# Hybrid decoder layer: the mixer's first loads, norms, weight splits and modulation sums placed anew

## The edit

- The seven small loads ahead of everything (c, the norm gains, columns of b_ada) are issued on ScalarE's queue instead of SyncE's.
- x tiles 2 to 7 are loaded by one transfer of 3 MB into the rows buffer after the fourth modulation sum, instead of one by one through two buffers; their squares are summed in one stretch on ScalarE with one rstd for the six, and VectorE scales the six in a row.
- In the first stage the transposes, modulations and copies of the next pair are placed ahead of the matmuls of the present pair or in their middle; VectorE takes three of the four early sums ahead of the first norm.
- The splits of groups 1 and 3 are placed one pair or unit earlier; the VectorE parts of units 14 and 16 are placed after the work of units 15 and 17 that does not depend on them.
- The late sums are taken in the order of the columns, one unit earlier in most places; the spreads over TensorE (a sum's rows added and laid out by a matmul with ones) and their takers move, the last one behind the last low unit; a y transpose of the u units is placed differently.

```diff
         def tile_of(cols, i):
             return cols[:, i // 2, :, (i % 2) * P:(i % 2 + 1) * P]
-        xa = [work[:, 0:D], work[:, D:2 * D]]
         hT = [stage[:, :].rearrange("p (k t) -> p k t", k=KT), work[:, 2 * D:3 * D].rearrange("p (k t) -> p k t", k=KT)]
...
         def kT(i):
             return rows[:, i, 2 * P:4 * P].rearrange("p (c t) -> p c t", c=2)
+        xa = [work[:, 0:D], work[:, D:2 * D]] + [rows[:, i, :] for i in range(2, NT)]
         half_a = [rows[:, i, 0:HALF] for i in range(NT)]
...
         mod_sum = [ada_sums[:, 0:D], ada_sums[:, D:2 * D], g1b[:, :], mix_gains[:, :], mix_gains[:, :], g2b[:, :]]
         GATES = (2, 5)
-        PIECES = [(0, 0), (1, 0), (2, 0), (2, 1), (5, 0), (5, 1), (3, 0), (4, 0)]
-        ADA_ORDER = [0, 1, 2, 3, 4, 5, 10, 11, 6, 7, 8, 9]
+        PIECES = [(0, 0), (1, 0), (2, 0), (2, 1), (3, 0), (4, 0), (5, 0), (5, 1)]
+        ADA_ORDER = list(range(12))
         N_EARLY = 4
...
         ada_taken = sem("ada_taken")
         ws_mm = sem("ws_mm")
-        xa_in = [sem("xa_in0"), sem("xa_in1")]
+        xa_in = [sem("xa_in0"), sem("xa_in1"), sem("xa_in_2_to_7")]
         rs1_made = sem("rs1_made")
...
         def _(sp):
-            sp.dma_start(cT[:, :], c.rearrange("a (p k) -> (a p) k", k=KT)).then_inc(norms_in, 16)
-            sp.dma_start(gain1[:, :], norm1_gain.rearrange("a (p k) -> (a p) k", k=KT)).then_inc(norms_in, 16)
-            sp.dma_start(gain2[:, :], norm2_gain.rearrange("a (p k) -> (a p) k", k=KT)).then_inc(norms_in, 16)
             ada_v = w_ada[0, :, :].rearrange("(p k) n -> p k n", k=KT)
-            with nc.allow_non_contiguous_dma(reason="small constants"):
-                for m, vec in enumerate((0, 1, 3, 4)):
-                    sp.dma_start(bcols[:, m, :], b_ada[0, vec * D:(vec + 1) * D].rearrange("(p k) -> p k", k=KT)
-                                 ).then_inc(norms_in, 16)
-
             def load_ada(n):
...
             def load_x(i):
-                if i >= 2:
-                    sp.wait_ge(xT_mm, i - 1)
-                sp.dma_start(xa[i % 2], x[0, i * P:(i + 1) * P, :]).then_inc(xa_in[i % 2], 16)
+                sp.dma_start(xa[i], x[0, i * P:(i + 1) * P, :]).then_inc(xa_in[i], 16)
...
             sp.dma_start(vgb, a_v_gain[0, :].partition_broadcast(P)).then_inc(const_in, 16)
             sp.dma_start(ogb, b_out_gain[0, :].partition_broadcast(P)).then_inc(const_in, 16)
-            load_x(2)
-            load_x(3)
-            sp.wait_ge(ada_sum, 2)
+            sp.wait_ge(ada_sum, N_EARLY)
+            sp.dma_start(rows[:, 2:NT, :], x[0, 2 * P:NT * P, :].rearrange("(i p) n -> p i n", p=P)).then_inc(xa_in[2], 16)
             group(1)
-            for i in range(4, NT):
-                load_x(i)
             with nc.allow_non_contiguous_dma(reason="small constants"):
...
                 if i:
                     pe.wait_ge(hT_made, i)
-                cols = xa[i % 2].rearrange("p (m k) -> p k m", k=KT)
+                cols = xa[i].rearrange("p (m k) -> p k m", k=KT)
                 for k in range(KT):
...
             for p in range(NT // 2):
                 alow(2 * p)
                 alow(2 * p + 1)
+                if p < NT // 2 - 1:
+                    x_transposes(2 * p + 2)
                 if p == 0:
...
                 qk_columns(p, 1)
                 if p < NT // 2 - 1:
-                    x_transposes(2 * p + 2)
+                    x_transposes(2 * p + 3)
                 qk_columns(p, 2)
                 qk_columns(p, 3).then_inc(qk_mm, 1)
-                if p < NT // 2 - 1:
-                    x_transposes(2 * p + 3)
...
             for n in range(3 * NT):
...
                 unit(n, 1)
             for n in range(3 * NT, 4 * NT):
+                if n in (24, 26, 30):
+                    spread({24: 2, 26: 3, 30: 4}[n])
+                unit(n, 0)
                 if UNITS[n - 2][0] == "av":
                     spatial(UNITS[n - 2][1])
-                if n in (25, 27, 29, 30):
-                    spread({25: 2, 27: 3, 29: 4, 30: 5}[n])
-                unit(n, 0)
-                if n > 3 * NT:
+                elif n > 3 * NT + 1:
                     y_transposes(n - 3 * NT - 1)
                 unit(n, 1)
+                if n == 3 * NT + 1:
+                    y_transposes(0)
             for n in range(4 * NT, 5 * NT):
-                if n in (36, 39):
-                    spread({36: 6, 39: 7}[n])
+                if n in (35, 38):
+                    spread({35: 5, 38: 6}[n])
                 unit(n, 0)
...
                     y_transposes(NT - 1)
                 unit(n, 1)
+            spread(7)
             for i in range(NT):
...
+            act.dma_start(cT[:, :], c.rearrange("a (p k) -> (a p) k", k=KT)).then_inc(norms_in, 16)
+            act.dma_start(gain1[:, :], norm1_gain.rearrange("a (p k) -> (a p) k", k=KT)).then_inc(norms_in, 16)
+            act.dma_start(gain2[:, :], norm2_gain.rearrange("a (p k) -> (a p) k", k=KT)).then_inc(norms_in, 16)
+            with nc.allow_non_contiguous_dma(reason="small constants"):
+                for m, vec in enumerate((0, 1, 3, 4)):
+                    act.dma_start(bcols[:, m, :], b_ada[0, vec * D:(vec + 1) * D].rearrange("(p k) -> p k", k=KT)
+                                 ).then_inc(norms_in, 16)
+
             act.wait_ge(norms_in, 16 * 7)
...
             chain.n += 1
             def x_norm(i):
-                act.wait_ge(xa_in[i % 2], 16 * (i // 2 + 1))
-                link(f(junk[:, :], xa[i % 2], ACT.Square, accum_out=ss1[:, i:i + 1]))
+                act.wait_ge(xa_in[i], 16)
+                link(f(junk[:, :], xa[i], ACT.Square, accum_out=ss1[:, i:i + 1]))
                 rstd(ss1[:, i:i + 1], rs1[:, i:i + 1], D).then_inc(rs1_made, 1)
+
+            def x_norms_left():
+                act.wait_ge(xa_in[2], 16)
+                for i in range(2, NT):
+                    link(f(junk[:, :], xa[i], ACT.Square, accum_out=ss1[:, i:i + 1]))
+                rstd(ss1[:, 2:NT], rs1[:, 2:NT], D).then_inc(rs1_made, 1)
             def group_high(g, h):
...
             act.wait_ge(ws_mm, 1)
             f(wsT[:, :, :].rearrange("p h t -> p (h t)"), OB[:, :], ACT.Copy).then_inc(o_ev, 1)
+            hT_high(0)
+            take_alow(0)
+            hT_high(1)
+            take_alow(1)
+            x_norms_left()
             for p in range(NT // 2):
-                hT_high(2 * p)
-                take_alow(2 * p)
-                hT_high(2 * p + 1)
-                take_alow(2 * p + 1)
                 if p < NT // 2 - 1:
-                    x_norm(2 * p + 2)
-                    x_norm(2 * p + 3)
+                    hT_high(2 * p + 2)
+                    hT_high(2 * p + 3)
                 take_qk(p)
-                if p in (1, 2):
-                    group_high(1, p - 1)
+                if p < NT // 2 - 1:
+                    take_alow(2 * p + 2)
+                    take_alow(2 * p + 3)
+                if p in (0, 1):
+                    group_high(1, p)
...
             for n in range(3 * NT):
...
                 if n in (3, 5):
                     group_high(2, (n - 3) // 2)
-                if n in (11, 12):
-                    group_high(3, n - 11)
+                if n in (10, 11):
+                    group_high(3, n - 10)
                 if n in (20, 21):
...
             for n in range(3 * NT, 4 * NT):
...
             def x_norm(i):
-                dve.wait_ge(rs1_made, i + 1)
-                ts(xa[i % 2], xa[i % 2], rs1[:, i:i + 1], None, ALU.mult).then_inc(xn_made, 1)
+                dve.wait_ge(rs1_made, min(i + 1, 3))
+                ts(xa[i], xa[i], rs1[:, i:i + 1], None, ALU.mult).then_inc(xn_made, 1)
             def modulate_xT(i):
...
                 if i >= 2:
                     dve.wait_ge(alow_mm, i - 1)
+                    dve.wait_ge(hT_lo_made, i - 1)
                 for k in range(KT):
...
             ada(0)
+            ada(1)
+            ada(2)
             x_norm(0)
-            ada(1)
+            ada(3)
+            x_norm(1)
             take(0)
-            x_norm(1)
-            ada(2)
-            ada(3)
-            take(1)
             group_low(0, 0)
             group_low(0, 1)
+            take(1)
             modulate_xT(0)
+            modulate_xT(1)
             hT_low(0)
-            modulate_xT(1)
             hT_low(1)
+            for i in range(2, NT):
+                x_norm(i)
             for p in range(1, NT // 2):
-                x_norm(2 * p)
-                x_norm(2 * p + 1)
                 modulate_xT(2 * p)
+                modulate_xT(2 * p + 1)
                 hT_low(2 * p)
-                modulate_xT(2 * p + 1)
                 hT_low(2 * p + 1)
-                if p in (2, 3):
-                    group_low(1, p - 2)
+                if p in (1, 2):
+                    group_low(1, p - 1)
...
                         group_low(2, (n - 4) // 2)
                     if n == 12:
-                        group_low(3, 0)
```

(26 more changed lines are left out.)

## The program it belongs to

```python
def reference(x, c, w_ada, b_ada, norm1_gain, norm2_gain, w_in, ...):
    c_act = jax.nn.silu(c)
    mod = c_act @ w_ada[l] + b_ada[l]                     # 1024 x 6144
    sh1, sc1, g1, sh2, sc2, g2 = jnp.split(mod, 6, axis=-1)
    h = rms_norm(x, norm1_gain) * (1.0 + sc1) + sh1
    proj = h @ w_in                                       # a_u a_v q k v r a_low
    a_u = jax.nn.gelu(proj[..., o[0]:o[1]])
    a_v = jax.nn.gelu(proj[..., o[1]:o[2]])
    y_a = sgu_mixer(a_u, a_v, a_v_gain, a_w_s, a_b_s)     # norm, causal mixing in chunks of 128
    y_b = gla_mixer(q, k, v, r, a_low, w_alpha, b_alpha, out_gain)   # gated linear attention
    x = x + g1 * (jnp.concatenate([y_a, y_b], axis=-1) @ w_out)
    h2 = rms_norm(x, norm2_gain) * (1.0 + sc2) + sh2
    x = x + g2 * hier_moe(h2, w_group, b_group, w_router, b_router, w1, w3, w2)   # 32 experts, top 2
    return rms_norm(x, final_gain)
```

## Baseline

| what | us |
| --- | --- |
| median of 3 runs | 1341.84 |
| the profiled execution | 1341.02 |
| its span | 1339.2 |
| TensorE matmul busy | 1130.0 (84%) |
| VectorE busy | 949.3 (71%) |
| ScalarE busy | 857.5 (64%) |
| GpSimd busy | 204.4 (15%) |

### Its profile

The page is one execution under the profiler, slowest core; times in us unless marked ns, Lnnn a source line. Parts: engine busy times, 40 slices in busy tenths (PEclk is TensorE's granted clock), DMA queues, the critical chain, the costliest instruction groups (busy, mean ns, idle before and its releaser), DMA issues.

```text
span 1339.2 us, 15742 instructions
## 1 busy us (share of the span) xinstructions
PE 1130.0 (84%) x5468; PEld 940.8 (70%) x5468; DVE 949.3 (71%) x1239; ACT 857.5 (64%) x1123; POOL 204.4 (15%) x158
## 2 busy tenths in 40 slices
PE   1386999988987969943899999999999999999930
PEld 1386877766875758843788888888888888888820
DVE  4744365552356653575599999999999999999828
ACT  2265364765952213431688988888988888888616
POOL 1010000000000000001023333223333223331022
PEclk9999999887998978965899999999999999999965
DMA  8356101001255525361599999999999999999767
GB/s 317 102 168 200 63 1 64 0 1 64 95 188 175 208 88 205 126 220 56 194 348 399 388 405 386 389 383 394 388 392 384 383 382 390 375 391 376 259 230 306
DMA packets 77663, 330.92 MB, mean 247 GB/s; under 512 B 13602, under 2 KB 14130, under 8 KB 50740
## 3 DMA queue, kind: packets, MB, share of 16 engines
q1 hardware_dynamic: 60820, 278.44, 54.9%
q0 software_dynamic: 10608, 29.37, 6.5%
q10 hardware_dynamic: 6192, 22.55, 4.1%
HBM read 300.97 MB, written 39.32 MB: 254 GB/s over the span
## 4 chain that ended last, share of the span: by engine, by line
PE 57%; DVE 26%; ACT 8%; issue 4%; DMA 4%; SPq 1%; POOL 0%; DVEq 0%; ACTq 0%; POOLq 0%
PE PJ L925 29%; PE PJ L742 15%; DVE expert_weights_low L1530 12%; PE PJ L720 4%; DVE rows_T_low L1721 3%; ACT silu L1209 1%; DMA mixer_work<-in_w_ada 1%; DMA mixer_work<-in_x 1%; PE SC L925 1%; DVE mix_gain_rows L1341 1%; PE SC L766 1%; PE OB L832 1%; PE SC L686 1%; PE SC L711 1%; DVE ada_sums L1341 1%
## 5 line engine op out<-in xcount | busy, mean ns | idle before, releaser
L1530 DVE TENSOR_TENSOR expert_weights_low<-expert_weights,expert_weights_high 128x2048 fp32r<-128x2048 f32 x210 | 471.4, 2287 | 12.1 <-ACT expert_weights_high L1191 12.1
L1191 ACT ACTIVATE expert_weights_high<-expert_weights 128x2048 fp32r<-128x2048 f32 x210 | 389.6, 1905 | 49.8 <-DVE expert_out L1735 33.9
L925 PE MATMUL PJ<-expert_weights_high,rows_T_high 128*128 128x512 f32 x560 | 224.3, 400 | 15.9 <-DVE rows_T_low L1721 15.7
L925 PE MATMUL PJ<-expert_weights_low,rows_T_high 128*128 128x512 f32 x560 | 220.4, 394 | 0.0
L925 PE MATMUL PJ<-expert_weights_high,rows_T_low 128*128 128x512 f32 x560 | 220.3, 393 | 0.0
L925 PEld LDWEIGHTS PJ<-expert_weights_high,rows_T_high 128*128 128x128 f32 x560 | 106.4, 190 | 43.9 <-issue 12.2
L1199 ACT ACTIVATE rows_T<-T,sh,a 128x128 f32<-128x128 f32 x280 | 101.4, 469 | 39.0 <-PE T L917 39.0
L925 PEld LDWEIGHTS PJ<-expert_weights_high,rows_T_low 128*128 128x128 f32 x560 | 106.5, 190 | 22.7
L925 PEld LDWEIGHTS PJ<-expert_weights_low,rows_T_high 128*128 128x128 f32 x560 | 106.6, 190 | 21.2
L925 PE MATMUL SC<-expert_weights_high,hidden_T_high 128*128 128x512 f32 x280 | 113.3, 405 | 7.0 <-DVE expert_weights_low L1530 7.0
L925 PE MATMUL SC<-expert_weights_high,hidden_T_low 128*128 128x512 f32 x280 | 110.4, 394 | 0.0
(11 more groups left out here) (294 smaller groups left out, 1915.2 us busy)
## 6 DMA issues: line engine op xcount, KB each, us to landing
expert_weights<-in_w SPq DMA_DIRECT2D x210, 1024.0 KB, 7.6
expert_out_scratch<-expert_out ACTq DMA_DIRECT2D x34, 512.0 KB, 8.1
mixer_work<-in_w_ada SPq DMA_DIRECT2D x8, 2048.0 KB, 8.9
expert_out_scratch<-zeros POOLq DMA_DIRECT2D x4, 2048.0 KB, 12.4
even_weights<-in_w_in SPq DMA_DIRECT2D x6, 1024.0 KB, 7.3
mixer_work<-in_x SPq DMA_DIRECT2D x8, 512.0 KB, 8.3
mixer_rows<-in_w_ada SPq DMA_DIRECT2D x2, 2048.0 KB, 18.3
odd_weights<-in_w_in SPq DMA_DIRECT2D x4, 1024.0 KB, 7.0
```

The lines of the kernel that those rows point to most:

```text
L925: last = mm(acc[:, :], lhs[:, k, :], rhs[:, k, cols], start=(k == 0 and m == 0), stop=(k == k_tiles - 1 and m == 2))
L1191: f(w_hi[:, n, half], raw[:, n, half], ACT.Copy).then_inc(hi_made[n], 1)
L1530: tt(w_lo[:, n, half], raw[:, n, half], w_hi[:, n, half].bitcast(F32), ALU.subtract).then_inc(lo_made[n], 1)
```

## Forecast, written ahead of the run

TensorE was taken to bound the mixer wherever its operands are ready, the change acting where they are not. Gains of 20 (start and pairs), 9 (middle) and 17 (late sums) made 46 us: 1341.84 becomes 1296 us, range 1284 to 1312.

## Timing with the edit

Change in run time: -2.6%.

The changed kernel takes 1306.48 us, the median of 4 runs (1302.46 to 1308.82), against 1341.78 us, the median of the kernel before with a fourth run: ratio 0.9737, 95% interval 0.9723 to 0.9751, 35.3 us faster. Its four runs lie within 6.4 us.

A forecast was written before the change was run, and what follows sets the result against it.

The forecast's parts named there:

- Pairs: First stage: next query/key pair's transposes and norms under this pair's matmuls; 18 us a pair, not 22.5; end near 129.
- Start: First stage up to the first query/key pair: small loads on ScalarE's queue, pair starts near 63 us instead of 68.55.
- about 3.5 us of issue leaves SyncE: Start of kernel: small loads go to ScalarE's queue; fourth sum should end near 36, modulation start near 42 us.
- Middle: 250 to 325 us, TensorE idle 11 us: split one unit earlier and deferred multiply return about 9 us.
- Late sums: 376 to 447 and 477 to 501 us: sums one unit earlier, last spread behind last low unit; 17 us back.
- leave about 5 us of wait: Late sums, both windows together: about 5 us of wait left where TensorE idled 10 and 11.5 us.
- The rival named: First pair held past 80 us by six norms and zero stores, VectorE stalls gated units; about 1348 us; slower: chance 0.03.

## Looking back

### Why the prediction was right in direction and range, and which steps of it missed

It forecast 1296 us in a range of 1284 to 1312; the kernel takes 1306.5, 35 us gained where 46 were summed.

**The main cause.** In three stages waits of TensorE are taken out by a new order of nearly the same work, and the three gains add up. With the whole first stage (loads, norms and query/key pairs, up to unit 0) put back the kernel took 1318.8 us (0.9835 of the kernel before, where the whole change has 0.9737), with the middle (the splits of group 3 and the VectorE parts of units 14 and 16) put back 1317.7 (0.9826), with the late modulation sums put back 1313.5 (0.9791). By their ratios that is 13, 12 and 7 us, each uncertain by 3 to 4, together 32 of the 35 measured. In the first stage the cause is the order inside the four query/key pairs: with this alone put back (and group 1's splits with it) the kernel took 1316.2 us (0.9826), 12 us longer, and the first unit's matmuls started at 147.0 us instead of 136.0. Before, the copies on ScalarE and the modulation on VectorE that the next pair needs ran behind a pair's matmuls; TensorE was idle 14.5 us between 68.5 and 150 us, and pairs started 23.0 us apart. Now they run while TensorE multiplies, which is idle 2.4 us between 69 and 136, and pairs start 17.9 us apart.

**Pairs: the step held.** 18 us a pair was forecast, 17.9 measured. One detail of it was wrong: no norm runs under the pairs, as it said; all six stand ahead of the first pair. The last pair's matmuls ended at 134.7 instead of the forecast 129 (149 before), by the step before it.

**Start: mis-sized, 5.5 us forecast and -0.6 measured.** The forecast had the first pair start at 63 us instead of 68.55: the four early modulation sums of VectorE earlier, less a wait for six norms. It started at 69.12. Two terms were off. First, "about 3.5 us of issue leaves SyncE" was taken for a gain, and the fourth sum was to end near 36; it ended at 39.5. The seven small loads, now on ScalarE's queue beside the 2 MB loads, landed late: the four of b_ada in 6.7 us (median) instead of 1.7, the last in 7.83. The first 2 MB were there at about 10.5 us (issued at 0.80, landed 9.7 us on), but ScalarE could take its first function only at 12.39, and VectorE, with some 1.8 us of small conversions behind that function's result, began its first sum at 15.09 instead of 13.04. Before, the same conversions stood in its wait for the 2 MB. The bulk started earlier, and what every sum waits for came later. The Trainium skill's page "DMA: Bandwidth & Descriptors", section "Queues, rings and completion order", says that a DMA engine goes round its queues packet by packet and drains one packet before it turns. The longer landing agrees with that, but no run here put the small loads back alone, so that cause is read from the traces and not tested by itself. That the fourth sum ended late accounts for 3.4 of the 6.1 us by which the pair came later than the forecast 63 (the modulation started at 45.4, not 42). Second, modulation and low-rank columns took the 10.9 us that the forecast left for them (45.36 to 56.24), and squares and rstd about the 10 counted (to 66.32); but scaling the third tile and transposing it, 2.8 us from there to the pair at 69.12, was in no term. TensorE stood 11.2 us before the third tile's transposes.

**That wait was worth less than it looks.** With only the first pair freed of it, by its transposes of the next two tiles in their old places, the pair started at 55.0 us, but the first unit came only 2.5 us sooner (133.5), since the second pair needs the norms' result whichever way.

**Middle: the step held.** 9 us were forecast from an earlier split and a deferred multiply; the stretch from unit 0 to the first spatial mixing matmul gave 11.1. With the old order put back two waits of TensorE returned, 3.8 us for the second split of the odd weights and 5.6 us for VectorE, with them the granted clock of 0.77 (0.91 in the changed kernel), and the time rose by 12 us. How the gain is shared between split and multiply is read from these waits; no run put one of them back alone.

**Late sums: mis-sized, 17 us forecast, 10.8 measured.** By its own terms (9.7 and 11.5 us idle, less 5) the forecast should have read 16. The wait for the last sum went as forecast: the low stage has 2.2 us of idle time left of 11.5. The step that failed was "leave about 5 us of wait" for the two stages together; 10.2 were left. The u stage alone kept 8.0 us idle, of 9.7 before. One sum, the eighth of all, had been put a unit ahead of its load: the 2 MB came at 385.35, VectorE was idle 2.2 us for them and then took 5.9 us for the sum and 2.3 for a weight split, and behind these stood the rows that TensorE transposes, for which it waited 5.45 us. With that one sum put back by a unit the stretch from the spatial mixing to the norm transposes had 184.1 us instead of 188.5, TensorE was idle 3.9 us in the u stage, and the kernel took 1298.2 us (0.9679). That this is near the forecast 1296 is in part chance, as the 6 us missing at the start are still missing in it.

**The rival named** (the six norms and GpSimd's four 2 MB stores of zeros hold the first pair past 80 us, the late stage stalls as much as it gains, 1348 us) did not come: the pair started at 69.1, and the zero stores, issued from 68.1 us on, came too late to hold it. The other mechanisms were there in part: the pair waited for the norms, and VectorE's sum stalled the u stage, but by less than the pairs and the low stage gained.

### What to carry to other kernels

Where a pair or tile repeats, look at what runs behind its last matmul and in front of the next one's first: a chain through three engines there cost its full 11.5 us each time, and with it one step earlier the pairs were 17.9 instead of 24.3 us apart, with the same 15717 instructions. A sum or copy that waits for its own load belongs in an in-order engine's program behind what others wait for, not ahead: one unit too early cost 4 us. Before counting an earlier start as a gain, follow the path to the next shared result: 12.8 us gained at the modulation were gone at the first pair (-0.6), and freeing that pair gave 2.5 at the first unit.

### What the runs showed of the hardware that was not expected

Behind a spread of 16 matmuls of one column each, TensorE ran slower. It was never idle before, in or behind the spread of 3.96 us, and yet its granted clock fell to 0.50, the lower level of 1.2 GHz. Windows of the kernel after, the spread, the 12 matmuls behind it, and later ones:

```profile
437.70:441.60 3.90, 3.90 (x17) 3.90 (x17) 2.51 (x4) 2.27 (x7) 0.00 (x0) 0.77 0.64 196
441.60:446.30 4.70, 4.70 (x12) 3.69 (x12) 0.00 (x0) 1.56 (x1) 0.00 (x0) 0.50 0.77 284
446.70:456.00 9.30, 9.30 (x42) 7.67 (x41) 6.05 (x10) 2.83 (x4) 0.00 (x0) 1.00 0.00 0
```

Twelve matmuls took 4.70 us there, where twelve take about 2.77 us at full clock, so this spread cost about 2 us beyond its own 4. The spread at 401 us in the same trace was followed by twelve in 4.36 us. What in the spread makes the clock fall was not tested. A window in which TensorE is busy throughout may still be one at half clock.

ScalarE loads a table ahead of both steps of each rstd of the first stage, the logarithm and the exponential: in the trace of the kernel after 1.28 us at 63.20 ahead of the logarithm at 64.49, and again 1.28 us at 64.81 ahead of the exponential at 66.10. The Trainium skill's page "ScalarE: Activation LUTs", section "Table sets: the hidden batching unit", counts one load for ln followed by exp, as one set has both. This kernel has two there, and the measurement decides. In the middle some have one: at 157.96 the logarithm runs without a load ahead of it, and 1.28 us of load follow at 158.27. With one rstd for six tiles ScalarE has 1103 instructions instead of 1123 and is busy 843.5 us instead of 857.5.

The kernel before repeated within 0.6 us in its first 4 runs and within 4.2 us in the 7 runs beside each set of experiments; the changed one within 6.4 us. In the profiled executions of the variants, stages that no edit had touched differed too: the start of unit 0 lay at 134.9 to 136.0 us, the middle had 161.4 to 166.0 us, the late stretch 187.3 to 191.4, and with the old first stage unit 0 started at 150.5 and at 153.5 us. What sets this is open.
